# The sum-of-squares matmul of four feed-forward blocks, issued one weight group earlier

**Trace summary.** One profiled execution on the slowest core, in us unless ns is written; L12 is line 12 of the kernel. 1 busy time (PEld: TensorE's weight loads), 2 busy tenths in 40 slices (PEclk: granted clock), 3 DMA queues, 4 the chain that ended last, 5 costly groups with the idle time before them and its releaser, 6 DMA issues.

```text
span 2672.4 us, 32487 instructions
## 1 busy us (share of the span) xinstructions
PE 2568.4 (96%) x11642; PEld 2033.0 (76%) x11642; DVE 1153.4 (43%) x1522; ACT 622.9 (23%) x1196; POOL 1574.2 (59%) x1325
## 2 busy tenths in 40 slices
PE   7999988999999998998999999999998998999998
PEld 2876446888888886676888888888887887888886
DVE  4343665445433313675533322333213575533311
ACT  3222432111211101175211110211102565211100
POOL 2523014766666776632666677666776763666675
PEclk9999999999999999998999999999999998999999
DMA  6311432223222332200322233223332321232232
GB/s 231 131 42 48 150 118 94 95 95 101 95 94 94 101 103 79 85 6 7 106 95 94 97 102 108 94 95 100 96 110 83 99 66 39 96 99 94 95 109 79
DMA packets 68930, 249.08 MB, mean 93 GB/s; under 512 B 7536, under 2 KB 10096, under 8 KB 68208
## 3 DMA queue, kind: packets, MB, share of 16 engines
q1 hardware_dynamic: 63936, 232.81, 26.6%
q10 hardware_dynamic: 4912, 15.16, 1.5%
HBM read 245.85 MB, written 2.10 MB: 93 GB/s over the span
## 4 chain that ended last, share of the span: by engine, by line
PE 90%; DVE 5%; ACT 2%; issue 1%; DMA 1%; POOL 0%; SPq 0%; DVEq 0%; ACTq 0%; POOLq 0%
PE pb L379 71%; PE pb L831 3%; PE pb L774 2%; PE pb L438 1%; PE pb L817 1%; PE pb L547 1%; PE pb L733 1%; PE pb L420 1%; PE pb L477 1%; PE pb L587 1%; PE pb L520 1%; PE pb L802 1%; PE pb L394 1%; PE pb L790 1%; ACT tb L1136 1%
## 5 line engine op out<-in xcount | busy, mean ns | idle before, releaser
L379 PE MATMUL pb<-ar,w_hi 128*128 128x512 f32 x5600 | 1738.8, 392 | 10.5 <-DVE ar L1282 4.6
L379 PEld LDWEIGHTS pb<-ar,w_hi 128*128 128x128 f32 x5600 | 1049.5, 188 | 245.4 <-issue 13.0
L379 PE MATMUL pb<-ar,w_lo 128*128 128x512 f32 x2800 | 1091.4, 390 | 0.0
L299 POOL TENSOR_TENSOR w_lo<-raw,w_hi 128x1024 fp32r<-128x1024 f32 x396 | 991.1, 2503 | 33.0
L295 POOL TENSOR_TENSOR still<-still 128x1 f32<-128x1 f32 x396 | 80.2, 203 | 954.0 <-PE pb L379 620.3
L379 PEld LDWEIGHTS pb<-ar,w_lo 128*128 128x128 f32 x2800 | 526.6, 188 | 110.3
L296 POOL TENSOR_SCALAR w_hi<-raw 128x1024 fp32r<-128x1024 f32 x396 | 423.2, 1069 | 0.0
L1540 DVE TENSOR_TENSOR tb<-pb,nb 128x512 f32<-128x512 f32 x88 | 60.8, 691 | 400.9 <-PE pb L379 400.9
L1461 DVE SCALAR_TENSOR_TENSOR x<-pb,x 128x512 f32<-128x512 f32 x48 | 36.5, 760 | 381.9 <-PE pb L379 381.9
L1546 DVE TENSOR_TENSOR ar<-tb,ar 128x512 f32 x88 | 156.2, 1775 | 90.9 <-ACT ar L1079 90.9
L1079 ACT ACTIVATE ar<-tb 128x512 f32 x88 | 55.6, 632 | 513.0 <-DVE tb L1543 513.0
(11 more groups left out here) (197 smaller groups left out, 2271.8 us busy)
## 6 DMA issues: line engine op xcount, KB each, us to landing
raw<-wstream SPq DMA_DIRECT2D x444, 512.0 KB, 3.5
x<-xt ACTq DMA_DIRECT2D x2, 2048.0 KB, 9.0
tb<-dft ACTq DMA_DIRECT2D x1, 2048.0 KB, 9.3
out<-x ACTq DMA_DIRECT2D x8, 256.0 KB, 2.2
rt<-nbias ACTq DMA_DIRECT2D x4, 384.0 KB, 3.4
nb<-nbias ACTq DMA_DIRECT2D x4, 384.0 KB, 3.3
tb<-ctxt ACTq DMA_DIRECT2D x1, 1024.0 KB, 13.5
rt<-rope ACTq DMA_DIRECT2D x1, 1024.0 KB, 4.9
```

The lines of the kernel that those rows point to most:

```text
L299: pool.tensor_tensor(w_lo[:, n % SPLIT, :], raw[:, j, :], w_hi[:, n % SPLIT, :].bitcast(F32), ALU.subtract).then_inc(s_split, 1)
L379: mm = pe.matmul(pb[:, bank, :], W[a][:, n % SPLIT, k * P:(k + 1) * P], rhs(b, k0 + k), start=(first and k == 0 and i == 0), stop=(last an ...
```

**Old kernel.**

- time, median of 3: 2674.26 us (2668.57 to 2676.2)
- the profiled execution's own time: 2674.26 us
- its span: 2672.4 us
- TensorE matmul busy: 2568.4 us, 96%
- GpSimd busy: 1574.2 us, 59%
- VectorE busy: 1153.4 us, 43%
- ScalarE busy: 622.9 us, 23%
- chain that ended last: TensorE 90%, VectorE 5%, ScalarE 2%
- mean granted TensorE clock: 0.979

**Computes.**

```python
def rms_norm_2(x, g):
    xf = x.astype(jnp.float32)
    y = xf * lax.rsqrt(jnp.mean(xf * xf, axis=-1, keepdims=True) + EPS)
    return (y * g.astype(jnp.float32)).astype(x.dtype)

def swiglu(h, w_gate, w_up, w_down):
    return (jax.nn.silu(h @ w_gate) * (h @ w_up)) @ w_down
...
        h = rms_norm_2(x, ffn1_norm[layer])
        x = x + 0.5 * swiglu(h, ffn1_w_gate[layer], ffn1_w_up[layer], ffn1_w_down[layer])
```

**Modification.** In each of the four feed-forward networks the sum-of-squares matmul of its input norm is issued in the middle of group 0 (ahead of step k = 4) in place of the middle of group 1. It is the same matmul, with the same wait for all eight additions to acc; the order on TensorE is what differs.

```diff
                     bank_free(t0 + j)
                     group(j, n0 + j, lambda b, k: H[b][:, k, :], h_ready(norm) if j == 0 else None,
-                          middle=(lambda: sum_squares(norm)) if j == 1 else None)
+                          middle=(lambda: sum_squares(norm)) if j == 0 else None)
                 with pe.Fori(1, JT // 2) as t:
```

**Forecast.** The prediction took TensorE, whose matmuls follow without idle time, to bound the four feed-forward stages. It added 9.8 us of waits and 5 us of lowered clock to 2674.3 us, giving 2689 us, range 2682 to 2696.

**Outcome.** The edit cost 0.56% of the run time.

The changed kernel took 2686.85 us (median of 6, 2682.27 to 2691.35) against 2674.94 us for the kernel before (median of 6, 2667.39 to 2676.2). By the two medians the kernel is 11.9 us slower, a quotient of 1.0045. The record's ratio, which is not the quotient of these two medians, is 1.0056, 95% interval 1.0042 to 1.007, or 15 us (11 to 19). Fifteen executions of the changed kernel are on record in all, 2682.27 to 2693.34 us. The profiled execution took 2687.65 us and its span is 2685.8 us.

What follows compares the result with a forecast made beforehand.

Steps and rivals of the forecast that it cites:

- The four stops: Start of the four feed-forward stages: TensorE waits for the last addition of squares, 2.45 us each, 9.8 us in all.
- Nothing is given back: Feed-forward starts: rstd comes about 3 us earlier and frees banks earlier, but TensorE never waited for them; no gain.
- The clock: Behind about three of the four stops TensorE runs partly at 1.2 GHz, losing 1.7 us each, 5 us in all.
- The way to end not slower: VectorE and GpSimd fall otherwise, last addition ends sooner, stops below 2 us, clock holds: 2680 us; chance of same 0.08.

**Why the prediction was right, and where one term was too large.**

**The main cause.** Moving the sum-of-squares matmul from the middle of the second weight group to the middle of the first made the kernel 11.9 us slower (2686.85 against 2674.94 us), because TensorE, which has no idle time in these stages, reaches it before VectorE has added the square of the last x tile. It stands for 2.25 to 2.30 us in each of four feed-forward networks, which makes 10.2 us with its restart, and behind one of these stops its clock fell, which cost 1.6 us more in the profiled execution. With the matmul at the same early place and the last square left out of the sum, so that nothing is to be waited for, the kernel took 2671.5 us beside 2671.4 for the kernel before (ratio 0.9994, 0.9984 to 1.0003), and each network its old time to 0.03 us: the whole cost comes with the wait.

**The four stops: right.** The forecast laid the end of the last addition against the place of the matmul 24 matmuls earlier and got 4 x 2.45 = 9.8 us. A network without a fall of the clock grew by 2.54 to 2.56 us, four of them by 10.2. In the second network the matmul was due at 1307.21, 0.23 us after the start of the one ahead of it at 1306.98, and started at 1309.66: 2.45 us late, just as forecast. (The profile's figure of 2.28 us counts from the modelled end of the matmul ahead.) The other 0.1 us had no term: the next matmul started 0.56 us behind the sum-of-squares matmul and not 0.45 as in the kernel before, both at the full clock.

**Nothing is given back: right.** The forecast held that an earlier rstd (the factor of the normalisation) buys nothing, as TensorE never waited for banks. With the matmul between the first and second group, where it finds the sum ready, rstd came half a group earlier than before and the time stayed (2672.3 us, ratio 1.0003, 0.9993 to 1.0012); each network took what it took before, to 0.03 us.

**The clock: right in kind, too large in size in the profiled execution.** The forecast put 1.7 us of low clock behind three of the four stops, 5 us in all. In the profiled execution the clock fell to 1.2 GHz behind one of the four (granted clock 0.50 in the 3 us behind it), at a price of 4.13 - 2.55 = 1.6 us, and the other three kept 2.4 GHz. So the price of a fall was well taken and the number of falls was not: it was taken over from one stop of 2.06 us elsewhere in the kernel that was followed by a fall. How many falls the other executions had is not known; they ran from 2682.27 to 2693.34 us.

Neither its length nor the work just ahead of it settles whether a stop of this kind is followed by a fall. In this execution the stop that ended at 2312.76 us was followed by one and the stop that ended at 1309.66 us was not, with TensorE busy for 0.70 and 0.72 us of the 3 us stretches that held them. The sum-of-squares matmuls of three other norms, which no version of the kernel moved, show the same more often: TensorE stands 2.17 us ahead of each of them, busy for 0.83 of the 3 us before. In the six profiled executions of this case that makes 18 such stops; in the first 1 us behind them the granted clock was 0.50 to 0.86 in 8 and 1.00 in 10 (2 of 3 low in the kernel before, all 3 in the changed one, none in the one without the last square). Two of them, both in the kernel before, 3 us ahead of the matmul and 1 us behind its start (us, busy us of the five engines, granted clock, DMA):

```profile
1037.54:1040.54 3.00, 0.83 (x5) 0.37 (x3) 1.38 (x2) 0.63 (x1) 2.52 (x4) 1.00 0.41 93
1040.54:1041.54 1.00, 1.00 (x2) 0.29 (x2) 0.00 (x0) 0.00 (x0) 1.00 (x1) 0.72 0.61 246
2021.57:2024.57 3.00, 0.83 (x5) 0.37 (x3) 1.38 (x2) 0.63 (x1) 2.52 (x4) 1.00 0.41 153
2024.57:2025.57 1.00, 1.00 (x2) 0.29 (x2) 0.00 (x0) 0.00 (x0) 1.00 (x1) 1.00 0.17 66
```

When the matmul was moved 1.36 us further ahead, the stops were 3.6 us long and the clock fell behind all four, at 1.4 to 1.6 us each. The Trainium skill, in TensorE: Matmul & The Clock Gate, section "What's actually happening", says that the monitor behind the clock gate runs freely of the kernel, so that the point of a change varies from run to run; the traces agree in so far as equal stops ended differently, and that it is the phase that decided was not tried.

In size the clock term was 3.4 us too high (5 against 1.6). The stops, 10.2 against 9.8 us, and a kernel before whose median came out at 2674.9 and not 2674.3 us took back 1 us of it, and the forecast of 2689 us ended 2 us above the measured median. That it came so close is in part this offset.

**The way to end not slower.** The forecast named an addition that ends sooner because VectorE and GpSimd fall otherwise in time. The changed kernel left to itself did not do that, but the lever is real. In three of the four networks the addition is late because the VectorE instruction ahead of it, the low part of the last H tile, takes 2.4 to 2.8 us beside GpSimd's low part of a weight group (2.37 us); in the third network the addition itself meets GpSimd's instruction and takes 2.85 in place of 0.68 us. When GpSimd was made to begin that one instruction only after the addition, VectorE's two took 0.75 and 0.68 us, the stops shrank to between nothing and 0.62 us, and the early matmul cost 2.2 us over the four networks (the kernel 2674.2 us beside 2671.4, ratio 1.0003, 0.9993 to 1.0012). So of the 10.2 us of stops some 8 go back to this contention. The Trainium skill, in SBUF - State Buffer, section "Who interferes with whom", says that a VectorE instruction with two SBUF inputs contends with a GpSimd instruction that reads SBUF, and that the one that comes second is blocked. The traces agree: in the second network of the changed kernel VectorE's instruction came at 1306.17, GpSimd's ran from 1306.08 to 1308.45, and VectorE's ended at 1309.00, 0.55 us after it; the VectorE instruction that came second ended 0.55 or 0.56 us behind GpSimd's in the other three networks too.

**What to carry to other kernels.**

On an engine that is busy all the time, the place of an instruction that waits for another engine is judged by one subtraction: when its operand is ready, less when the engine gets there. If that is above zero, the engine stands for so long, once for each time the stage runs, and moving the instruction further ahead costs its full amount (1.36 us ahead, 1.33 us more of stop). If it is below zero, there is that much room and no more: here 3.02 us (1309.36 - 1306.34), against a move of 5.44. Within that room the place did not matter: half a group earlier the time was the same. A result that is only wanted later should stand behind the point where its operand has become ready; if it must come earlier, first shorten the chain that makes the operand, here by keeping GpSimd from an instruction of the same span. Stops of TensorE of 2.1 to 2.3 us carry a second price that comes at some times and not at others, so it is to be put into a range rather than into a sum.

**What the runs showed of the hardware.**

- Stops of equal length end differently for the clock: of 18 stops of 2.17 us 8 were followed by 1.2 GHz, of four of 2.25 to 2.30 us one, and of four of 3.6 us all. A fall cost 1.4 to 1.6 us in a stream of matmuls that had no other idle time.
- A stop cost about 0.1 us over its length: the matmul behind the first one started 0.56 us after it in place of 0.45, at the full clock.
- One VectorE instruction on 128 x 512 float32 with two inputs in SBUF took 0.75 us alone and 2.4 to 2.85 us when GpSimd had begun an instruction of 2.4 us up to 0.5 us before it; it ended 0.55 us behind GpSimd's each time. Where GpSimd's came second by 0.22 us, it was GpSimd's that grew, to 2.74 us. With that single GpSimd instruction held back until the addition was done (1.7 to 2.1 us idle before it), each network grew by what was left of its stop and 0.2 to 0.4 us, much as the changed kernel's networks did, so the delay of the weights cost nothing that shows.
